# Recurrence of an encoder layer: backward units off TensorE's diagonal, units in turn, a second copy of their factors, and two loads moved to GpSimd

## The chip, the cores and the metric

The kernel runs on one core of one Trainium2 chip. The metric is the device time of one execution in microseconds (us), lower is better; the median of several runs is compared. A profile of one further execution gives what each engine did and when.

## The reference, cut to what matters

One encoder layer over 1024 tokens of width 1024: a mixer of three head groups (neighbourhood attention, RWKV-7 recurrence, cross-attention into a memory), an output projection, and a mixture of experts. The change touches the recurrence. It has 4 heads of width 64 and runs once forward and once backward, and the two results are added:

```python
def step(state, inp):
    r_t, w_t, k_t, v_t, kk_t, a_t = inp
    sa = jnp.einsum('bhvk,bhk->bhv', state, -kk_t)
    state = (state * w_t[:, :, None, :]
             + sa[..., None] * (kk_t * a_t)[:, :, None, :]
             + v_t[..., None] * k_t[:, :, None, :])
    return state, jnp.einsum('bhvk,bhk->bhv', state, r_t)
...
for d, (lw, la, rev) in enumerate(((lw_f, la_f, False), (lw_b, la_b, True))):
    ...
    ys.append(wkv7_scan(rh, heads(decay), heads(kd), vh, kk, heads(a), rev))
y = ys[0] + ys[1]
```

## The kernel before, in words

Everything is float32. The stages follow each other on the core: `projection` (up to about 404 us of the profile), `attention` (to about 530), `scan` (530 to 657, the recurrence), `rwkv_out` and `out_projection_router`, and `experts`.

**Chunks and units.** The recurrence takes 64 tokens (a chunk) at a time, in 16 steps (`NCH`). Inside a chunk the work is products of 64 x 64 matrices. A unit is a direction d (0 forward, 1 backward) with a pair p of heads; `UNITS` (L133) lists the four as (0,0), (0,1), (1,0), (1,1). The two heads of a pair lie on partitions 0-63 and 64-127 (`HEADS`, L1140). Every product is issued once per head, and in the kernel before it reads partitions p0:p1 and writes the same partitions of PSUM: head 0 uses the quadrant of TensorE's array from rows 0-63 to columns 0-63, head 1 the one from rows 64-127 to columns 64-127, so both lie on the diagonal. A forward unit takes chunk i in step i, a backward unit chunk 15-i (`step_chunk`, L138).

**Data.** Four factors per unit and chunk (128 x 4 x 64) were stored to DRAM by the projection (`p_dram`). `load_products` (L1124) brings them back, two transfers of 256 KB a chunk, into one of three slots of `s.units`. `load_inverses` (L1131) brings 32 x 32 blocks in eight transfers of 8 KB into one of four slots of `s.ring`. The first two chunks are loaded at the head of the attention stage (L953 to L957).

**SP's queue in the recurrence** (L1180 to L1206): for chunk i from 2 on, wait until y of step i-3 is summed, issue the two product loads, wait for u of step i-4, issue the eight inverse loads, then half a row block of `w_out` or of x (256 KB, L1185 and L1188), wait for the low products of step i-2, and issue the other half. There are 32 such pieces in all; out weights first, x after them. They are read by the stages behind the recurrence.

**TensorE's order in one step i** is written out by hand (L1227 to L1276):

- w (L1236, L1238): for each unit, state product and value product, 4 products a unit. Waits: masked factors, the unit's state (`s_out`), and that y of the step before was read (`y_out`).
- factors of unit 0 for step i+1: `products(i + 1, 0)`, four products of 128 columns (L1218) and four of 64 (L1222).
- FIRST (L1247), inverse times w, 2 products a unit; then `products(i + 1, 1)`.
- LOW (L1255); then `products(i + 1, 2)`.
- U (L1263); then `products(i + 1, 3)`.
- state and y (L1272, L1275), 10 products a unit.

**Round trips.** ScalarE copies w out of PSUM (L1376, `w_out`), with the scaling of the state (L1374) ahead of it for each unit; it copies FIRST (L1379) and U (L1382). VectorE masks the factors of a unit for the next step (L1285, `masked`, one operation of 128 x 384), adds LOW and w (L1334), updates the state (L1342) and stores or adds y (L1345, L1347). VectorE's order in a step: statistics of finished chunks (L1290 to L1321, only in the second half of the steps), masks 0 and 1, the four L1334, masks 2 and 3, then the state and y of each unit. Each product waits for the copy of its own unit.

**GpSimd** does nothing in this stage before the change.

**Attention, for comparison.** L1006 multiplies 64 x 64 blocks with 176 to 276 columns; for R = 0 the two products of a pair lie on the diagonal, for R = 1 off it (`slot`, L926: `return h if R == 0 else 1 - h`, and the output starts at `slot(R, h) * HALF_P`). L1019 turns blocks of 64 x 64: both products of a pair go to the same column side, and the side changes with every block (`o0 = a % 2 * HALF_P`).

**Elsewhere.** L152 is a plain DMA issued by GpSimd early in the kernel, L311 (`products<-pj_unit`) another one of 2 MB. `exponents` (L555) writes `s.ec`, the decay of a unit over a chunk, indexed by unit.

## Time and profile before

| what | us |
|---|---|
| runs of the kernel before | 1293.48, 1293.91, 1298.71 |
| their median | 1293.91 |
| the profiled execution's own time | 1293.44 |
| its span, first to last instruction | 1291.7 |
| TensorE busy in the span | 1182.1 (92%) |
| VectorE, ScalarE, GpSimd busy | 549.6, 307.8, 201.4 |

How to read it: a busy TensorE is one with a matmul in flight. Matmuls are pipelined, so the duration of a single record (0.22 us for 64 columns) is longer than the pace at which they start; paces are read from starts, and a float32 matmul shows as two records. In a timeline, "x16" means sixteen records in a row merged into one line: its time is from the first start to the last end. "PEclk" is the granted clock of TensorE, 1.00 being full speed. The wait "issue" is time in which an engine waited for nothing that the profile shows.

### The profile page before, as it was taken

What the parts mean: (1) busy time and instruction counts of PE and PEld (TensorE: products, weight loads), DVE (VectorE), ACT (ScalarE), POOL (GpSimd) and SP (SyncE); (2) the same over time, 40 slices, a digit from 0 to 9 for tenths busy, and PEclk for the clock granted to TensorE, in tenths of its full rate; (3) what the DMA queues carried; (4) which work ended last, traced back from release to release, by engine and by line L of the source; (5) the groups of instructions that cost most, each with busy time, mean ns of one, the idle gap of its engine ahead of it and who ended that gap; (6) DMA issues with size and microseconds to landing.
All of it is one profiled execution on the core that took longest, in us unless ns stands there. A gap on an engine that the chain in (4) does not pass through costs nothing. (4 is left out here: it accounts for less than half of the span.)

```text
span 1291.7 us, 24045 instructions
## 1 busy us (share of the span) xinstructions
PE 1182.1 (92%) x9806; PEld 662.1 (51%) x9806; DVE 549.6 (43%) x1308; ACT 307.8 (24%) x788; POOL 201.4 (16%) x248
## 2 busy tenths in 40 slices
PE   6999999999997988999999998399999999998783
PEld 5534444444444666899964555144444444444442
DVE  4358355999693554556744345111211111111010
ACT  5153116322303666433421122000000000000000
POOL 0201310300001333000000012301012423330121
PEclk9989999999998999999999998599999999999987
DMA  8411531322204623255406414339989898989990
GB/s 313 108 27 47 176 73 47 123 72 99 49 33 116 156 87 102 66 152 149 141 27 250 176 65 168 111 146 357 373 338 378 331 381 330 381 322 391 396 349 25
DMA packets 110884, 240.00 MB, mean 186 GB/s; under 512 B 36532, under 2 KB 71812, under 8 KB 105400
## 3 DMA queue, kind: packets, MB, share of 16 engines
q1 hardware_dynamic: 94168, 190.15, 41.2%
q0 software_dynamic: 16608, 48.33, 10.8%
q8 instruction: 77, 1.26, 0.4%
q14 instruction: 31, 0.25, 0.1%
...
## 5 line engine op out<-in xcount | busy, mean ns | idle before, releaser
L501 PE MATMUL pj_ps<-hT,pj_w 128*128 128x512 f32 x576 | 254.1, 597 | 0.0
L501 PEld LDWEIGHTS pj_ps<-hT,pj_w 128*128 128x128 f32 x576 | 108.3, 191 | 136.1 <-issue 135.5
L1395 PE MATMUL ps_out<-w_out,mixT 128*128 128x512 f32 x256 | 112.3, 594 | 2.1 <-PEq L2274 1.8
L2014 PE MATMUL ex_py<-wd,ex_hT 128*128 128x512 f32 x256 | 112.6, 593 | 1.0 <-DVE proj L2140 1.0
L2171 DVE TENSOR_TENSOR ex_hid<-ex_pu,ex_sg 128x512 f32<-128x512 f32 x16 | 11.1, 692 | 205.8 <-PE ex_pu L2034 205.8
L2098 ACT ACTIVATE ex_sg<-ex_pg 128x512 f32<-128x512 f32 x16 | 9.6, 597 | 318.1 <-PE ex_pg L2026 318.1
L711 DVE RECIPROCAL mixT<-mixT 128x1024 f32<-128x1024 f32 (+1 forms) x11 | 68.9, 6262 | 24.1 <-ACT mixT L631 19.1
L1395 PEld LDWEIGHTS ps_out<-w_out,mixT 128*128 128x128 f32 x256 | 47.9, 190 | 59.5 <-issue 59.4
L2014 PEld LDWEIGHTS ex_py<-wd,ex_hT 128*128 128x128 f32 x256 | 47.5, 190 | 55.3 <-issue 54.0
L1580 POOL DMA_INDIRECT slot_tokens<-op_entry,op_slot x16 | 15.5, 971 | 289.2 <-DVE op_slot L1708 285.5
L2140 DVE SCALAR_TENSOR_TENSOR proj<-ex_py,idx,proj 128x1024 f32<-128x1024 f32 x16 | 20.5, 1284 | 92.4 <-PE ex_py L2014 92.4
L2026 PE MATMUL ex_pg<-proj 128*128 128x512 f32 x128 | 58.1, 607 | 1.3 <-DVE proj L2133 1.3
L2026 PE MATMUL ex_pg<-mixT,proj 128*128 128x512 f32 x128 | 56.3, 593 | 1.3 <-DVE proj L2133 1.3
L2034 PE MATMUL ex_pu<-mixT,proj 128*128 128x512 f32 x128 | 56.3, 592 | 0.0
L2034 PE MATMUL ex_pu<-proj 128*128 128x512 f32 x128 | 56.3, 592 | 0.0
L505 PE MATMUL pj_ps<-proj,hT 128*128 128x512 f32 x128 | 55.5, 594 | 0.0
L1922 POOL DMA_INDIRECT out<-proj,idx x16 | 16.4, 1023 | 245.2 <-DVE proj L2140 245.2
L1285 DVE TENSOR_TENSOR wd<-sc_ps,cst 128x384 f32<-128x384 f32 x64 | 35.7, 557 | 31.1 <-PE sc_ps L1222 29.8
L1218 PE MATMUL sc_ps<-proj 64*64 64x128 f32 x512 | 40.9, 270 | 1.0 <-PEq L1177 1.0
L2026 PEld LDWEIGHTS ex_pg<-proj 128*128 128x128 f32 x128 | 24.9, 195 | 32.9 <-issue 31.2
L2026 PEld LDWEIGHTS ex_pg<-mixT,proj 128*128 128x128 f32 x128 | 24.2, 190 | 31.7 <-issue 30.1
L505 PEld LDWEIGHTS pj_ps<-proj,hT 128*128 128x128 f32 x128 | 24.2, 190 | 30.5 <-issue 30.5
...
## 6 DMA issues: line engine op xcount, KB each, us to landing
wd<-in_moe_w_down SPq DMA_DIRECT2D x21, 2048.0 KB, 9.9
proj<-in_moe_w_gate SPq DMA_DIRECT2D x11, 2048.0 KB, 14.7
proj<-in_moe_w_up SPq DMA_DIRECT2D x11, 2048.0 KB, 20.3
mixT<-in_moe_w_gate SPq DMA_DIRECT2D x10, 2048.0 KB, 15.6
mixT<-in_moe_w_up SPq DMA_DIRECT2D x10, 2048.0 KB
...
products<-pj_unit POOLq DMA_DIRECT2D x4, 2048.0 KB, 9.9
proj<-products SPq DMA_DIRECT2D x32, 256.0 KB, 3.5
```

The source lines that it names most:

```text
L501: mm = pe.matmul(ps[:, t % 2, half, :], w_tile(t)[:, n, :], s.hT[:, n, half * 512:(half + 1) * 512], start=(n == 0), stop=(n == KD - 1))
L505: mm = pe.matmul(ps[:, t % 2, half, :], s.hT[:, n, b * P:(b + 1) * P], w_v[:, n, :], start=(n == 0), stop=(n == KD - 1))
L711: then(dve.reciprocal(std[:, 0:ln], std[:, 0:ln]))
L1218: pe.matmul(ps[p0:p1, n, 0, m * P:(m + 1) * P].rearrange("p (f t) -> p f t", f=2), f[p0:p1, n, 2 + m, :], f[p0:p1, n, 0:2, :], start=True, ...
L1285: dve.tensor_tensor(lm[:, i % 2, n, :, :].rearrange("p f c -> p (f c)"), ps[:, n, 0, 0:6 * HD], s.l_mask[UNITS[n][0]], ALU.mult).then_inc( ...
L1395: mm = pe.matmul(s.ps_out[:, t % 2, half * 512:(half + 1) * 512], s.mixT[:, k, t * P:(t + 1) * P], s.w_out[:, k, half * 512:(half + 1) * 5 ...
L1580: pool.indirect_dma_start(out=s.tok_dram, out_offset=bass.IndirectOffsetOnAxis(ap=slot[:, k, t:t + 1], axis=0), in_=entry[:, t, k, :], in_ ...
L1922: pool.indirect_dma_start(out=rows, out_offset=bass.IndirectOffsetOnAxis(ap=s.idx[:, e, ROW_WRITE:ROW_WRITE + 1], axis=0), in_=y[:, e % 2, ...
L2014: mm = pe.matmul(py[:, half, :], hT[:, j, :], wd[e % 2][:, j, half * 512:(half + 1) * 512], start=(j == 0), stop=(j == KF - 1))
L2026: mm = pe.matmul(pg[:, :], xT[:, u, j, :], wg[u][:, j, :], start=(j == 0), stop=(j == KD - 1))
L2034: mm = pe.matmul(pu[:, :], xT[:, u, j, :], wu[u][:, j, :], start=(j == 0), stop=(j == KD - 1))
L2140: dve.scalar_tensor_tensor(out=y[:, e % 2, :], in0=py[:, :, :].rearrange("p a n -> p (a n)"), scalar=weight[:, e:e + 1], in1=acc[:, e % 2, ...
```

## The change

- `UNITS` is ordered by pair first: (0,0), (1,0), (0,1), (1,1), so that units 2p and 2p+1 are the forward and the backward unit of pair p. The places of factors, inverses and `s.ec` follow.
- A backward unit's w, FIRST, LOW and U products go off the diagonal: they read partitions p0:p1 and write the opposite half. The inverses of backward units are therefore stored in the opposite half. Their state and y products stay on the diagonal.
- The factors of backward units from chunk 2 on are multiplied from a second copy, `s.crossed`, in which the heads are swapped, so that these products lie off the diagonal and land where they did before. GpSimd loads it, two transfers of 128 KB a chunk (`load_crossed`), into one of two slots; TensorE waits for it before the first product of the chunk.
- On TensorE, w alternates between the two units of a pair, and the factors are split in two: `products(i + 1, p)` (128 columns) and `turn_factors(i + 1, p)` (64 columns), both for the two units of a pair. Pair 0 has both parts ahead of FIRST, pair 1 the first part behind FIRST and the second behind LOW. Nothing stands between U and state and y any more.
- The 32 pieces of `w_out` and x are issued by GpSimd in place of SP, with the same waits.

One thing is not in the cut below: two semaphores, `crossed_in0` and `crossed_in1`, are added in `hybrid_layer`.

```diff
@@ -130,7 +130,7 @@
 S_PROD = 0
 S_R, S_K, S_V, S_LW, S_LA, S_LG = (C_RW + n for n in (0, 2, 4, 6, 7, 8))
 S_BONUS = (S_R, S_R + 1)
-UNITS = [(d, p) for d in range(2) for p in range(RW_PAIRS)]
+UNITS = [(d, p) for p in range(RW_PAIRS) for d in range(2)]
 HALVES = [(h, half) for h in range(2) for half in range(2)]
 SIDE = 32
 
@@ -553,12 +553,11 @@
                     .then_inc(taken, 1)
 
             def exponents(d, p):
-                n = 2 * d + p
                 act.wait_ge(cum_ready, 2 * p + d + 1)
                 incl = lw[d] if d else cum[d]
                 act.activation(unit[d][:, :, 0, :], unit[d][:, :, 0, :], ACT.Exp, scale=-DECAY)
                 act.activation(unit[d][:, :, 1, :], chunks(incl), ACT.Exp, scale=-DECAY)
-                act.activation(s.ec[:, n, :], chunks(cum[d])[:, :, CHUNK - 1], ACT.Exp, scale=-DECAY).then_inc(exped_part, 1)
+                act.activation(s.ec[:, 2 * p + d, :], chunks(cum[d])[:, :, CHUNK - 1], ACT.Exp, scale=-DECAY).then_inc(exped_part, 1)
                 act.wait_ge(exped_part, 2 * p + d + 1)
                 act.activation(cum[d], incl, ACT.Exp, scale=DECAY).then_inc(exped, 1)
 
@@ -1121,20 +1120,33 @@
                     act.activation(ptb[:, k % 2, :, 0:cols], ps_t[:, :, 0:cols], ACT.Copy).then_inc(pt_ready, 1)
 
 
+def opposite(p0, d):
+
+    return (p0, p0 + HD) if d == 0 else (HD - p0, P - p0)
+
+
 def load_products(sp, s, i):
 
     for d in range(2):
         src = bass.AP(s.p_dram.tensor, (2 * d * NCH + step_chunk(i, d)) * P * 4 * CHUNK, [[4 * CHUNK, P], [NCH * P * 4 * CHUNK, 2], [1, 4 * CHUNK]])
-        sp.dma_start(s.units[i % 3][:, 2 * d:2 * d + 2, :, :].rearrange("p n f t -> p n (f t)"), src).then_inc(s.unit_in[i % 3], 16)
+        sp.dma_start(s.units[i % 3][:, d::2, :, :].rearrange("p n f t -> p n (f t)"), src).then_inc(s.unit_in[i % 3], 16)
+
+
+def load_crossed(pool, s, i):
+
+    for p0, p1 in HEADS:
+        src = bass.AP(s.p_dram.tensor, ((2 * NCH + step_chunk(i, 1)) * P + HD - p0) * 4 * CHUNK, [[4 * CHUNK, HD], [NCH * P * 4 * CHUNK, 2], [1, 4 * CHUNK]])
+        pool.dma_start(s.crossed[p0:p1, i % 2, :, :, :].rearrange("p n f t -> p n (f t)"), src).then_inc(s.crossed_in[i % 2], 16)
 
 
 def load_inverses(sp, s, i):
 
-    for q, (h, half) in enumerate(HALVES):
+    for h, half in HALVES:
         for d in range(2):
             matrix = ((d * 2 + h) * NCH + step_chunk(i, d)) * 2 + half
             src = bass.AP(s.t_dram.tensor, matrix * SIDE * SIDE, [[SIDE, SIDE], [P * SIDE * SIDE, 2], [1, SIDE]])
-            sp.dma_start(s.ring[q * SIDE:(q + 1) * SIDE, i % 4, 2 * d:2 * d + 2, half * SIDE:(half + 1) * SIDE], src).then_inc(s.ring_in[i % 4], 16)
+            r0 = opposite(h * HD, d)[0] + half * SIDE
+            sp.dma_start(s.ring[r0:r0 + SIDE, i % 4, d::2, half * SIDE:(half + 1) * SIDE], src).then_inc(s.ring_in[i % 4], 16)
 
 
 HEADS = [(0, HD), (HD, P)]
@@ -1162,6 +1174,7 @@
         wu, st, stp, sq = (room[:, a * HD:b * HD] for a, b in ((0, 4 * NU), (4 * NU, 5 * NU), (5 * NU, 6 * NU), (6 * NU, 6 * NU + 4 * RW_PAIRS)))
         wu = wu.rearrange("p (n f v) -> p n f v", n=NU, f=4)
         st, stp = (t.rearrange("p (n v) -> p n v", n=NU) for t in (st, stp))
+        s.crossed = room[:, 2048:3072].rearrange("p (u n f t) -> p u n f t", u=2, n=RW_PAIRS, f=4)
         sq = s.sq = sq.rearrange("p (b a n v) -> p b a n v", b=2, a=2, n=RW_PAIRS)
         moment = s.moment
         ps = c.enter_context(nc.psum_tensor("sc_ps", [P, NU, 2, 512], F32))
@@ -1179,20 +1192,6 @@
 
         @block.sync
         def _(sp):
-            def load_piece(n):
-                k, half = n // 2, slice(n % 2 * 512, n % 2 * 512 + 512)
-                if k < KD:
-                    sp.dma_start(s.w_out[:, k, half], s.inp["w_out"][k * P:(k + 1) * P, half]).then_inc(s.w_out_in, 16)
-                else:
-                    t = k - KD
-                    sp.dma_start(s.x1[:, t, half], s.inp["x"][t * P:(t + 1) * P, half]).then_inc(s.x1_in[t // 2], 16)
-
-            def load_pieces(i):
-                load_piece(2 * (i - 2))
-                if i >= 3:
-                    sp.wait_ge(low_sum, NU * (i - 1))
-                load_piece(2 * (i - 2) + 1)
-
             for i in range(2, NCH):
                 if i >= 3:
                     sp.wait_ge(y_sum, NU * (i - 2))
@@ -1200,70 +1199,108 @@
                 if i >= 4:
                     sp.wait_ge(u_sum, NU * (i - 3))
                 load_inverses(sp, s, i)
-                load_pieces(i)
-            for i in range(NCH, NCH + 2):
-                sp.wait_ge(y_sum, NU * (i - 2))
-                load_pieces(i)
+
+        @block.gpsimd
+        def _(pool):
+            def load_piece(n):
+                k, half = n // 2, slice(n % 2 * 512, n % 2 * 512 + 512)
+                if k < KD:
+                    pool.dma_start(s.w_out[:, k, half], s.inp["w_out"][k * P:(k + 1) * P, half]).then_inc(s.w_out_in, 16)
+                else:
+                    t = k - KD
+                    pool.dma_start(s.x1[:, t, half], s.inp["x"][t * P:(t + 1) * P, half]).then_inc(s.x1_in[t // 2], 16)
+
+            for i in range(2, NCH + 2):
+                if i >= 3:
+                    pool.wait_ge(y_sum, NU * (i - 2))
+                if i < NCH:
+                    load_crossed(pool, s, i)
+                load_piece(2 * (i - 2))
+                if i >= 3:
+                    pool.wait_ge(low_sum, NU * min(i - 1, NCH))
+                load_piece(2 * (i - 2) + 1)
 
         @block.tensor
         def _(pe):
-            def products(i, n):
-                if n == 0:
+            def factors(i, n):
+                d, p = UNITS[n]
+                crossed = d == 1 and i >= 2
+                f = s.crossed[:, i % 2, p, :, :] if crossed else s.units[i % 3][:, n, :, :]
+                return f, [(p0, opposite(p0, crossed)) for p0, p1 in HEADS]
+
+            def products(i, p):
+                if p == 0:
                     pe.wait_ge(s.unit_in[i % 3], 32 * (i // 3 + 1))
-                f = s.units[i % 3]
-                if i:
-                    pe.wait_ge(masked, (i - 1) * NU + n + 1)
-                for m in range(2):
-                    for p0, p1 in HEADS:
-                        pe.matmul(ps[p0:p1, n, 0, m * P:(m + 1) * P].rearrange("p (f t) -> p f t", f=2), f[p0:p1, n, 2 + m, :], f[p0:p1, n, 0:2, :],
-                                  start=True, stop=True)
-                for m in range(2):
-                    for p0, p1 in HEADS:
-                        mm = pe.matmul(ps[p0:p1, n, 0, 2 * P + m * HD:2 * P + (m + 1) * HD], f[p0:p1, n, 2 + m, :], s.fold[p0:p1, :], start=True, stop=True)
-                mm.then_inc(prods, 1)
-
-            for n in range(NU):
-                products(0, n)
+                    if i >= 2:
+                        pe.wait_ge(s.crossed_in[i % 2], 32 * (i // 2))
+                for n in (2 * p, 2 * p + 1):
+                    f, sides = factors(i, n)
+                    if i:
+                        pe.wait_ge(masked, (i - 1) * NU + n + 1)
+                    for m in range(2):
+                        for p0, (o0, o1) in sides:
+                            pe.matmul(ps[o0:o1, n, 0, m * P:(m + 1) * P].rearrange("p (f t) -> p f t", f=2), f[p0:p0 + HD, 2 + m, :], f[p0:p0 + HD, 0:2, :],
+                                      start=True, stop=True)
+
+            def turn_factors(i, p):
+                for n in (2 * p, 2 * p + 1):
+                    f, sides = factors(i, n)
+                    for m in range(2):
+                        for p0, (o0, o1) in sides:
+                            mm = pe.matmul(ps[o0:o1, n, 0, 2 * P + m * HD:2 * P + (m + 1) * HD], f[p0:p0 + HD, 2 + m, :], s.fold[p0:p0 + HD, :], start=True, stop=True)
+                    mm.then_inc(prods, 1)
+
+            for p in range(RW_PAIRS):
+                products(0, p)
+                turn_factors(0, p)
             for i in range(NCH):
                 f, t_inv, b = s.units[i % 3], s.ring[:, i % 4], i % 2
-                for n, (d, p) in enumerate(UNITS):
-                    at, ch = i * NU + n, step_chunk(i, d)
-                    pe.wait_ge(masked, at + 1)
-                    pe.wait_ge(s_out, at + 1)
-                    if i:
-                        pe.wait_ge(y_out, at - NU + 1)
-                    for p0, p1 in HEADS:
-                        pe.matmul(ps[p0:p1, n, 1, W:W + HD], f[p0:p1, n, 0, :], st[p0:p1, n, :], start=True, stop=False)
-                    for p0, p1 in HEADS:
-                        mm = pe.matmul(ps[p0:p1, n, 1, W:W + HD], lm[p0:p1, b, n, 2, :], vt[p0:p1, p, ch, :], start=False, stop=True)
-                    mm.then_inc(w_sum, 1)
+                for p in range(RW_PAIRS):
+                    two = (2 * p, 2 * p + 1)
+                    for n in two:
+                        at, d = i * NU + n, UNITS[n][0]
+                        pe.wait_ge(masked, at + 1)
+                        pe.wait_ge(s_out, at + 1)
+                        if i:
+                            pe.wait_ge(y_out, at - NU + 1)
+                        for p0, p1 in HEADS:
+                            o0, o1 = opposite(p0, d)
+                            pe.matmul(ps[o0:o1, n, 1, W:W + HD], f[p0:p1, n, 0, :], st[p0:p1, n, :], start=True, stop=False)
+                    for n in two:
+                        d = UNITS[n][0]
+                        for p0, p1 in HEADS:
+                            o0, o1 = opposite(p0, d)
+                            mm = pe.matmul(ps[o0:o1, n, 1, W:W + HD], lm[p0:p1, b, n, 2, :], vt[p0:p1, p, step_chunk(i, d), :], start=False, stop=True)
+                        mm.then_inc(w_sum, 1)
                 if i + 1 < NCH:
                     products(i + 1, 0)
+                    turn_factors(i + 1, 0)
                 pe.wait_ge(s.ring_in[i % 4], 128 * (i // 4 + 1))
-                for n in range(NU):
+                for n, (d, p) in enumerate(UNITS):
                     at = i * NU + n
                     pe.wait_ge(w_out, at + 1)
                     for p0, p1 in HEADS:
-                        mm = pe.matmul(ps[p0:p1, n, 1, FIRST:FIRST + HD], t_inv[p0:p1, n, :], wu[p0:p1, n, 0, :], start=True, stop=True)
+                        o0, o1 = opposite(p0, d)
+                        mm = pe.matmul(ps[o0:o1, n, 1, FIRST:FIRST + HD], t_inv[p0:p1, n, :], wu[p0:p1, n, 0, :], start=True, stop=True)
                     mm.then_inc(first_sum, 1)
                 if i + 1 < NCH:
                     products(i + 1, 1)
-                for n in range(NU):
+                for n, (d, p) in enumerate(UNITS):
                     at = i * NU + n
                     pe.wait_ge(first_out, at + 1)
                     for p0, p1 in HEADS:
-                        mm = pe.matmul(ps[p0:p1, n, 1, LOW:LOW + HD], lm[p0:p1, b, n, 0, :], wu[p0:p1, n, 1, :], start=True, stop=True)
+                        o0, o1 = opposite(p0, d)
+                        mm = pe.matmul(ps[o0:o1, n, 1, LOW:LOW + HD], lm[p0:p1, b, n, 0, :], wu[p0:p1, n, 1, :], start=True, stop=True)
                     mm.then_inc(low_sum, 1)
                 if i + 1 < NCH:
-                    products(i + 1, 2)
-                for n in range(NU):
+                    turn_factors(i + 1, 1)
+                for n, (d, p) in enumerate(UNITS):
                     at = i * NU + n
                     pe.wait_ge(low_out, at + 1)
                     for p0, p1 in HEADS:
-                        mm = pe.matmul(ps[p0:p1, n, 1, U:U + HD], t_inv[p0:p1, n, :], wu[p0:p1, n, 2, :], start=True, stop=True)
+                        o0, o1 = opposite(p0, d)
+                        mm = pe.matmul(ps[o0:o1, n, 1, U:U + HD], t_inv[p0:p1, n, :], wu[p0:p1, n, 2, :], start=True, stop=True)
                     mm.then_inc(u_sum, 1)
-                if i + 1 < NCH:
-                    products(i + 1, 3)
                 for n, (d, p) in enumerate(UNITS):
                     at, ch = i * NU + n, step_chunk(i, d)
                     pe.wait_ge(u_out, at + 1)
```

## Rows read from the trace of the kernel before

**Rows 1.** Stretches: us; busy time (count) by engine; clock, DMA share, GB/s.

```profile
core 0: us, PE busy (x) PEld busy (x) DVE busy (x) ACT busy (x) POOL busy (x), PEclk, DMA share, GB/s
530.00:657.00 127.00, 121.64 (x3584) 120.26 (x3584) 81.01 (x294) 48.98 (x270) 0.00 (x0) 1.00 0.45 135
595.00:650.00 55.00, 53.49 (x1601) 53.20 (x1597) 39.68 (x146) 23.50 (x124) 0.00 (x0) 1.00 0.47 144
...
831.00:1180.00 349.00, 346.43 (x939) 162.91 (x940) 54.44 (x64) 17.48 (x32) 81.28 (x113) 0.99 0.85 331
```

**Rows 2.** Timeline, TensorE, first step and the one from 540.81: start, us, engine, line.

```profile
533.27 0.31 PE L1236 MATMUL sc_ps<-wd,proj 64*64 64x64 f32 x4
...
540.81 0.28 PE L1236 MATMUL sc_ps<-wd,proj 64*64 64x64 f32 x4
...
541.59 0.33 PE L1236 MATMUL sc_ps<-wd,proj 64*64 64x64 f32 x4
...
541.84 0.64 PE L1218 MATMUL sc_ps<-proj 64*64 64x128 f32 x8
...
542.51 0.66 PE L1247 MATMUL sc_ps<-wd,proj 64*64 64x64 f32 x16
...
545.92 0.31 PE L1272 MATMUL sc_ps<-wd 64*64 64x64 f32 x4
...
548.26 0.31 PE L1236 MATMUL sc_ps<-wd,proj 64*64 64x64 f32 x4
```

**Rows 3.** Timeline, all engines, the last step, which has no factor products.

```profile
649.75 0.31 PE L1236 MATMUL sc_ps<-wd,proj 64*64 64x64 f32 x4
...
649.98 0.28 DVE L1342 SCALAR_TENSOR_TENSOR wd<-sc_ps,ec,wd 128x64 f32<-128x64 f32 x1 [0.17 <-PE sc_ps L1275]
...
650.32 0.17 DVE L1310 RECIPROCAL moment<-moment 128x4 f32<-128x4 f32 x1
...
651.26 0.23 ACT L1376 ACTIVATE wd<-sc_ps 128x64 f32<-128x64 f32 x1
...
651.70 0.82 PE L1255 MATMUL sc_ps<-wd 64*64 64x64 f32 x16
652.04 0.75 DVE L1334 TENSOR_TENSOR wd<-sc_ps,wd 128x64 f32<-128x64 f32 x4
...
652.36 0.82 PE L1263 MATMUL sc_ps<-wd,proj 64*64 64x64 f32 x16
...
653.02 0.28 PE L1272 MATMUL sc_ps<-wd 64*64 64x64 f32 x4
```

**Rows 4.** Waits of TensorE, 533 to 655: line, what for, us in total, times, longest.

```profile
PE sc_ps L1275 <- issue: 1.4, 1, 1.4
```

**Rows 5.** Timeline, TensorE, part of the attention stage.

```profile
479.30 0.46 PE L1006 MATMUL at_ps_s<-proj 64*64 64x253 f32 x2
...
479.45 0.63 PE L1006 MATMUL at_ps_s<-proj 64*64 64x253 f32 x6
479.95 0.80 PE L1019 MATMUL at_ps_t<-at_diag,at_pr 64*64 64x64 f32 x36
```

**Rows 6.** Groups by line, VectorE, 530 to 656: count, busy us, mean ns, idle before.

```profile
L1285 DVE TENSOR_TENSOR wd<-sc_ps,cst 128x384 f32<-128x384 f32 x64 | 35.7, 557 | 31.1 <-PE sc_ps L1222 29.8
```

**Rows 7.** Groups by line, GpSimd, 40 to 52 us.

```profile
L152 POOL DMA_DIRECT2D bias<-in_neg_fill x16 | 8.2, 541 | 41.8 <-DVE proj L798 41.8
```

**Rows 8.** DMA issues, whole run: queue, count, KB each, median us to landing.

```profile
products<-pj_unit POOLq DMA_DIRECT2D x4, 2048.0 KB, 9.9
...
w_out<-in_w_out SPq DMA_DIRECT2D x16, 256.0 KB, 3.0
...
bias<-in_neg_fill POOLq DMA_DIRECT2D x4, 126.5 KB, 3.3
```

**Rows 9.** Timeline of SP's DMA issues in the step from 540.81.

```profile
541.02 1.08 SPq L1128 DMA_DIRECT2D proj<-products  x2
542.14 4.65 SPq L1137 DMA_DIRECT2D proj<-inverses  x8
546.83 0.90 SPq L1185 DMA_DIRECT2D w_out<-in_w_out  x2
```

1 line of the change is left out of this document (added).

## The prediction, made before the changed kernel was run

> **What bounds the kernel now.** I read the stretches first. The recurrence (`scan`) runs from 530 to 657 us with TensorE busy for 121.6 of 127 us, VectorE 81, ScalarE 49, GpSimd 0, at full clock [rows 1]. The experts behind it are bound by TensorE as well, 346.4 of 349 us [rows 1]. So what the recurrence saves, the whole run saves.
>
> Then one step, on TensorE's timeline [rows 2]. S is the start of L1236. A clean step is 7.45 us long (540.81 to 548.26), with no gap: w products S+0 to 1.03; L1218 and L1222 of unit 0 to 1.70 (0.67); L1247 (0.47); unit 1 (0.67); L1255 (0.47); unit 2; L1263; unit 3; then state and y (L1272, L1275) from S+5.11 for 2.34. The first step starts at 533.27 and the last at 649.75 [rows 2, 3]: 15 steps of 7.77 on average, so about 4.7 us are stalls, the largest of which the waits put down to "issue" [rows 4]. I leave them as they are.
>
> What does a small product cost? The sixteen L1247 records last 0.66, the last one 0.22: 15 gaps in 0.44, 29 ns each. A float32 product of 64 columns is two records (8 products, 16 records), and two products run side by side: head 0 in the quadrant from rows 0-63 to columns 0-63, head 1 in the other one on the diagonal. So a pair of products costs two slots of 58 ns; L1218, with 128 columns, costs slots of 109 ns (0.67 less four slots of 58, over 4).
>
> **Part 1: backward units off the diagonal, two units in turn.** Attention has that pattern already. L1019 changes the column side with every pair: 36 records, 35 gaps in 0.80 - 0.22 = 0.58 us, 17 ns each [rows 5], over three in a slot. L1006 does one pair on the diagonal, then one off it: two records at 479.30, the other six only from 479.45 [rows 5]. I read from this that records start in program order: the second pair's first record waits until the first pair's second may start, and then both run. The rule: n pairs cost 2n slots, minus one for each change between diagonal (D) and off (O).
>
> The Trainium skill (TensorEngine Tiling (Array Packing), Key Properties) says more: the four 64x64 tiles operate independently. The trace does not bear that out for L1006, whose second pair has its quadrants free at 479.30 and waits. What it would give is rival 3.
>
> The new step by my rule:
> - w: units 0 and 1 alternate. Unit 3 still waits for the state of the step before: its L1236 starts at S+0.78 today where the pace gives S+0.70 [rows 2], because its L1342 starts only 0.23 after S [rows 3]. New: S+0.79, two more products at 0.06 each, the next D at S+0.97. Gain 0.06.
> - products and turn_factors of units 0 and 1 (each D D O O): 8 slots of 109 and 8 of 58 are 1.34; less one of 109 and three of 58: 1.05 with the overlap into L1247, which starts 1.00 later, at S+1.97. ScalarE's last w copy ends at S+1.74 (651.49 against 649.75 [rows 3]), so nothing waits.
> - L1247, D O D O: 0.23. Bound above: 0.47, if the wait ahead of each unit keeps it at today's pace.
> - products of units 2 and 3: 0.65. L1255 starts at S+2.86.
> - From here TensorE has too little to do. Today 0.67 of products hide every round trip; only the last step shows them bare: L1255 to L1263 0.66 through VectorE, L1263 to L1272 0.66 through ScalarE [rows 3]. New: L1255 (0.23) and turn_factors of units 2 and 3 (0.35) fit into the first, only L1263 (0.23) lies in the second. State and y start at S+2.86+1.32 = S+4.18.
> - state and y stay on the diagonal: 2.34. Step: 6.52.
>
> VectorE: from the tenth step on the statistics stand at the step's head, S+0.57 to 2.29 (650.32 to 652.04 [rows 3]); two masks of 0.56 [rows 6] come behind them, so the first L1334 is free at S+3.41, where its sum is there at S+3.20 (0.34 behind L1255 [rows 3]). That adds 0.2 in these steps at the most. The last two masks run to about S+4.9, ahead of the first L1342 at S+5.0. All of VectorE's work, 39.7 us in 55 [rows 1] or 5.4 a step, fits into 6.5. Here the skill has a rule that speaks against the change (the same page, PSUM Bottleneck): the copies out of PSUM do not speed up with the products. By it the step would end where the copies let it; the two bare trips are that effect, 0.5 us of idle TensorE a step, and the sum above has them already.
>
> I take 6.60 (6.52, 0.1 for VectorE on average, nothing more), bounds 6.45 and 6.85 (L1247 at its old pace, a little for the waits). Against 7.46 that is 0.86 a step (0.61 to 1.01). Fourteen steps (i = 1 to 14) have it: 12.0 us. Step 0 computes the factors of step 1, which are not crossed: its products stay D (1.34 and 0.87), w 0.97, L1247 0.23, then 1.32 and 2.34: 7.07 against 7.54, 0.4 us. The last step has no products, and the first products of all are D: 0.
>
> **Part 2: second copy.** GpSimd issues two transfers of 128 KB a step. It is idle in this stage [rows 1]; it issues a plain transfer in 0.54 us [rows 7], and one of 126.5 KB lands 3.3 us later [rows 8]. They are issued when y of step i-3 is summed, about 0.21 after S, as SP's loads are today (541.02 [rows 9]); both have landed at S+0.21+1.08+3.3 = S+4.6. TensorE's new wait needs them at the next step's S+0.97, 7.6 later; behind that wait stands all of TensorE's work. Slack 3.0 us: cost 0. As a condition: period at least landing + 0.3 us. The traffic of the stage, 135 GB/s at 0.45 of the DMA engines [rows 1], grows by 14 times 0.26 MB = 3.7 MB on 17, in 115 us instead of 127: about 0.6. If that cover goes, rival 4.
>
> **Part 3: out weights and x on GpSimd.** SP issues in a step two products (1.08), eight inverses (4.65) and two pieces (0.90) [rows 9], 6.6 of 7.45 us. With steps of 6.6 it would be at its limit; without the pieces it needs 5.7. So this part costs nothing and keeps part 1 whole. The 32 pieces stand behind the same counts as before; the last is asked for with the last L1255, 4 us before the stage ends, and they are read only in the stages behind. No crossed load stands behind a wait that ends later than its own. Placement of inverses, ec and units: same bytes, same count, 0.
>
> **Sum.** 12.0 + 0.4 = 12.4 us, against the profiled execution's 1293.4 (span 1291.7 and 1.7 around it): 1281.0. The median of the runs shown is 1293.9, 0.5 above it, inside their spread.
>
> **Rivals.** 0.5%, or 6.5 us, is about what a measurement of this kernel can tell from no change.
> 1. *Round trips and stalls eat half.* If L1247 keeps its pace (+0.23 a step) and waits and statistics cost 0.2 more, the step is 7.0: 6.7 us saved, 1287; with the stalls grown by 2 us, since TensorE takes its code faster, 1289. For: every unit has a wait of its own, L1019 has none. Against: nearly all these waits are met early. Chance 0.12.
> 2. *The order gives no overlap,* so the change doesn't do what it says. Then w 1.14, factors 1.34, L1247 0.47, factors 0.87, L1255 and turn_factors 0.94, a bare trip 0.66, 2.34: 7.76 a step, 4.2 us slower, 1298 (inside 0.5%). Against: [rows 5]. Chance 0.04.
> 3. *Quadrants fully independent:* factors 0.67 and 0.44 in place of 1.0 and 0.65, step about 6.0: 21 us saved, 1273. Chance 0.04.
> 4. *Slower: the crossed copies land late.* Place: TensorE, at the first product of each step from i = 1. With a landing of L the step becomes L + 0.3. It decides from L = 7.2 (gain gone); L = 8 gives 8.3 a step, 14 times 0.84 more than today, 1305. Bounds for L: 3.0 (SP's loads of w_out) and 9.9 (2 MB by GpSimd) [rows 8]. For: more DMA work, and a queue that stands idle beside SP's today. Against: the nearest row in size is the 3.3. Chance 0.05.
>
> **How the numbers follow.** My forecast has 0.75; its own range is 1278 to 1285.5 (1.01 and 0.61 a step, and 1 us of stalls either way). The range takes rival 1 in: 1277 to 1289. Outside stay rivals 2, 3 and 4 and tails of 0.06. Faster by over 0.5% (under 1287.4): 0.75 + 0.04 + 0.02 of rival 1 = 0.81. Within: 0.10 of rival 1 + 0.04 = 0.14. Slower: 0.05.
>
> **What would show it.** On TensorE's timeline: clean steps of 6.6 from the second on, the first 7.1; L1247's sixteen records in 0.45 rather than 0.66; L1255 to L1263 and L1263 to L1272 both 0.66 from start to start, the waits there ended by VectorE and ScalarE; state and y still 2.34. No wait of TensorE for a DMA. The stages behind unchanged, 12 us earlier. I am wrong if clean steps are over 6.9 or under 6.4, if TensorE waits for the crossed copy, or if its granted clock falls in the recurrence.

## The result and the profile after

The changed kernel takes 1305.6 us (median; 1302.2 to 1309.6) where the kernel before takes 1294.1 in the same comparison. The ratio is 1.008, interval 1.0063 to 1.0098: slower, by 8 to 13 us, where 1281.0 was forecast. The profiled execution of the changed kernel took 1298.1 us (span 1296.4), shorter than any ordinary run of it; its stages ahead of the recurrence ended 3.1 us sooner than in the profile of before (first product of the recurrence at 527.42 against 530.57). The stage in question shows the loss all the same: from its first product to the first product of the out projection it lasts 134.63 us, before 126.72. So it lost 7.9 us; the rest of the 11.5 between the medians no trace shows. From the first product of the out projection to the end of the span both kernels take the same 634.4 us, within 0.1. The medians here are those of fast runs; a single execution of e9 that took 2388 us is left out of them.

The stretches of the changed kernel, columns as in [rows 1]: 114 us inside the recurrence, and two stages behind it.

```profile
536.00:650.00 114.00, 89.01 (x3139) 83.70 (x3136) 66.78 (x255) 43.88 (x236) 31.76 (x54) 0.97 0.62 165
657.00:787.00 130.00, 124.67 (x537) 65.26 (x533) 50.94 (x146) 25.55 (x46) 3.97 (x4) 0.99 0.33 124
787.00:1290.00 503.00, 444.09 (x1508) 219.77 (x1506) 84.91 (x178) 28.43 (x55) 117.12 (x165) 0.94 0.79 307
```

In [rows 1] TensorE was busy for 96% of the recurrence. Now it is busy for 89.0 of 114 us, 78%. The DMA share is 0.62, as forecast. (The second line begins at a fixed time, while the stage it covers began later than before, at 662.05.)

Now one step. TensorE's timeline, the second step (i = 1), in which nothing goes wrong:

```profile
537.43 0.27 PE L1268 MATMUL sc_ps<-wd,proj 64*64 64x64 f32 x2
...
538.31 0.27 PE L1268 MATMUL sc_ps<-wd,proj 64*64 64x64 f32 x2 [0.25 <-DVE proj L1382]
538.32 0.27 PE L1273 MATMUL sc_ps<-proj,wd 64*64 64x64 f32 x2
...
538.53 0.33 PE L1242 MATMUL sc_ps<-proj 64*64 64x128 f32 x2
538.56 0.32 PE L1242 MATMUL sc_ps<-wd 64*64 64x128 f32 x2
538.66 0.31 PE L1242 MATMUL sc_ps<-proj 64*64 64x128 f32 x2
538.71 0.28 PE L1242 MATMUL sc_ps<-wd 64*64 64x128 f32 x2
...
538.99 0.27 PE L1250 MATMUL sc_ps<-cst,proj 64*64 64x64 f32 x3
539.04 0.26 PE L1250 MATMUL sc_ps<-cst,wd 64*64 64x64 f32 x2
...
539.22 0.22 PE L1284 MATMUL sc_ps<-wd,proj 64*64 64x64 f32 x1
...
539.89 0.61 PE L1293 MATMUL sc_ps<-wd 64*64 64x64 f32 x14
...
540.66 0.72 PE L1302 MATMUL sc_ps<-wd,proj 64*64 64x64 f32 x16
541.31 0.33 PE L1309 MATMUL sc_ps<-wd 64*64 64x64 f32 x4
...
543.59 0.27 PE L1268 MATMUL sc_ps<-wd,proj 64*64 64x64 f32 x2
```

From 537.43 to 543.59 are 6.16 us, against 7.45 of a clean step in [rows 2], and less than the 6.60 forecast. So the overlap is there, and more of it than expected. The clean step is the exception, though. The 15 steps from start to start take 8.10 us on average (7.39, 6.16, 10.07, 7.97, 8.00, 7.96, 8.99, 8.30, 7.51, 8.31, 7.84, 10.33, 7.33, 7.96, 7.39); before they took 7.77. What a step lost can be seen in the next one:

```profile
551.50 0.27 PE L1309 MATMUL sc_ps<-proj,wd 64*64 64x64 f32 x3 [2.72 <-issue]
551.61 0.22 PE L1312 MATMUL sc_ps<-wd,proj 64*64 64x64 f32 x1
551.61 0.22 PE L1309 MATMUL sc_ps<-proj,wd 64*64 64x64 f32 x1
```

TensorE stands for 2.72 us in the middle of the state products, which wait for nothing. The waits from 530 to 660 us, summed (engine, line, what ended the wait: us in total, times, longest; PE is the product, PEld the weight load ahead of it, so most of the idle time stands in both):

```profile
PEld sc_ps L1268 <- issue: 7.3, 16, 1.2
...
PE sc_ps L1309 <- issue: 7.0, 4, 2.7
PE sc_ps L1312 <- issue: 6.3, 5, 2.0
...
PE sc_ps L1250 <- issue: 2.7, 2, 1.7
...
PE sc_ps L1302 <- issue: 2.0, 1, 2.0
...
PE sc_ps L1293 <- issue: 1.7, 1, 1.7
PE sc_ps L1268 <- DVE proj L1382: 1.5, 6, 0.3
...
PE sc_ps L1302 <- DVE wd L1371: 0.4, 2, 0.2
```

Nearly all of it is "issue", and no line names a DMA: the crossed copies are always in time. Counted from product start to product start, there are 16 pauses of over 0.55 us with 25.3 us in all; before there were 4 with 4.1. They come at odd places (state, y, turn_factors, L1293, L1302), but not at random ones. The table, cut to nine of the sixteen, is worked out from the starts in the timeline; records are weight loads and products together.

```
first product after pause   pause   records since the pause before
551.50                      2.94    254
560.29                      1.83    506
569.16                      1.49    506
574.36                      1.90    250
583.18                      2.17    506
605.74                      0.96    250 (after one at 601.57)
610.57                      1.19    256
615.56                      1.91    250
648.35                      1.22    250
```

Every distance is about 250 records or twice that, and in one of the experiments (e11) it is 1768 twice, seven times that. A step has 448 such records, and the trace shows six semaphore instructions of TensorE beside them, 454 in all. With these counted in, each distance between two pauses of the changed kernel is exactly 256 or 512 instructions, and e11's long ones are 1792, seven times 256. So the pauses stand at the ends of equal blocks of TensorE's code, and the profile lists transfers of code beside the data. DMA queues and issues of the changed kernel, 530 to 655 us (queue: packets, MB, share of 16 engines; then us from issue to landing):

```profile
q0 software_dynamic: 3824, 11.80, 31.6%
q1 hardware_dynamic: 16162, 7.86, 26.7%
q8 instruction: 27, 0.44, 1.5%
...
proj<-products SPq DMA_DIRECT2D x26, 256.0 KB, 3.7
w_out<-in_w_out POOLq DMA_DIRECT2D x15, 256.0 KB, 4.7
...
wd<-products POOLq DMA_DIRECT2D x26, 128.0 KB, 4.4
proj<-inverses SPq DMA_DIRECT2D x109, 8.0 KB, 3.7
```

Queue q8 moves 0.44 MB in 27 packets, 16 KB each, and 15 steps of 454 instructions are 27 blocks of 256. A step thus needs 1.8 blocks of code. TensorE uses one up in 4.20 us at the old pace (7.44 x 256 / 454) and in 3.47 at the new one. The reading: it now reaches the end of a block before the next block is there.

The trace shows the wait itself, when the times of the single q8 transfers are laid beside the pauses. All 16 pauses of the changed kernel end 1.21 to 1.61 us after a q8 transfer has ended. (That of 551.50: the transfer ran from 549.03 to 550.16.) Only about 11% of TensorE's products in the stage start 1.2 to 1.7 us behind such an end, so this is no accident. Over all 18 kernels of this document there are 180 pauses; 170 lie whole blocks apart, at most one instruction off, and end 1.21 to 1.68 us after a q8 transfer; the other ten are all in e13. The transfer of a block is hardly longer than before, 1.12 us on average against 1.07. It starts later: 2.03 us behind the first record of the block in use, against 1.20.

Not all of the 7.9 us lies in the steps. The fifteen steps lost 5.0, the last step 0.65 (6.20 against 5.55 to its last product), and 2.3 lie behind it, where TensorE waits for the other engines to end the stage. First the line of the kernel before, then that of the changed one:

```profile
PE ps_out L1395 <- PEq L2274: 1.8, 1, 1.8
PE ps_out L1432 <- PEq L2312: 4.1, 1, 4.1
```

GpSimd is the last: the instruction DRAIN with which it ends the stage begins at the last piece of x and lasts 5.5 us. In every kernel here whose pieces stand on SP or behind the stage this wait is 1.8 us; with them on GpSimd it is 2.4 to 4.1 (in e6, where sixteen come at once, 19.4).

### The profile page after: what moved, and what is told of

Read it like the earlier page. It is cut to its first block and busy times, and to the rows that moved or that the text cites. A ratio compares the mean times of both kernels' runs of the same rounds, so it can differ in the third digit from the quotient of the medians.

```text
span 1296.4 us, 24073 instructions
## 1 busy us (share of the span) xinstructions
PE 1162.7 (90%) x9806; PEld 640.0 (49%) x9806; DVE 546.0 (42%) x1308; ACT 309.3 (24%) x788; POOL 237.2 (18%) x308
## 5 line engine op out<-in xcount | busy, mean ns | idle before, releaser
L1322 DVE TENSOR_TENSOR wd<-sc_ps,cst 128x384 f32<-128x384 f32 x64 | 32.6, 550 | 16.6 <-PE sc_ps L1250 16.6
L1072 DVE CUSTOM_DVE_ANT_0 at_ssb<-at_ps_s,at_table 128x253 f32<-128x253 f32 (+1 forms) x64 | 24.0, 408 | 34.9 <-issue 34.9
```

Of the source, the lines that this page charges most:

```text
L1072: dve.tensor_tensor_reduce(ssb[R][:, k % 2, 0:n], ps_s[:, k % 2, R, 0:n], table, -1.0, 3.0e38, ALU.add, ALU.min, nm[:, k % 2, R:R + 1]).th ...
L1322: dve.tensor_tensor(lm[:, i % 2, n, :, :].rearrange("p f c -> p (f c)"), ps[:, n, 0, 0:6 * HD], s.l_mask[UNITS[n][0]], ALU.mult).then_inc( ...
```

## The experiments

Table of the two kernels and all 16 experiments, read from the starts in each one's timeline: the stage as above, mean and shortest of the 15 steps, pauses over 0.55 us (count, sum), then the timed comparison. Each ratio is to runs of the kernel before in the same comparison, whose median was 1296.2 for e1 to e4, 1293.7 for e5 to e8, 1293.0 for e9 to e12 and 1296.2 for e13 to e16; so medians of different groups are compared by their ratios. The stage and the steps are those of one profiled execution. It can lie beside the median: that of the changed kernel took 7.5 us less, that of e7 8.5 us more. A difference of 0.2 us a step between two profiles is therefore not shown by them alone.

```
                        stage   mean  shortest  pauses    median us, ratio [interval]
before                 126.72   7.77  7.44      4,  4.1   1294.1
after                  134.63   8.10  6.16     16, 25.3   1305.6, 1.008  [1.0063, 1.0098]
e1_pieces_sp           140.13   8.66  7.05     14, 27.4   1305.6, 1.006  [1.0034, 1.0085]
e2_no_copy             127.72   7.76  7.12      6,  8.0   1297.6, 1.0001 [0.9983, 1.0019]
e3_before_pool_pieces  130.58   7.92  7.44      6,  6.9   1299.6, 1.0022 [0.9999, 1.0045]
e4_all_diagonal        134.77   8.14  7.71      6,  4.8   1306.6, 1.0067 [1.0039, 1.0095]
e5_few_copies          128.08   7.75  6.17     14, 19.8   1325.0, 1.0253 [1.0207, 1.0298], with another result
e6_x_late              147.99   8.01  6.11     15, 20.3   1317.6, 1.0189 [1.0151, 1.0227]
e7_copy_unused         137.37   8.32  7.12     12, 14.9   1301.6, 1.0059 [1.0036, 1.0082]
e8_before_split        149.93   9.24  8.50      8,  8.8   1315.9, 1.0178 [1.014,  1.0215]
e9_less_traffic        133.68   8.23  6.16     14, 23.5   1302.7, 1.0082 [1.0054, 1.011]
e10_less_no_copies     123.84   7.57  6.11     12, 17.4   1318.7, one execution, with another result
e11_less_plain         122.93   7.51  7.11      5,  4.7   1289.2, 0.9973 [0.9949, 0.9996]
e12_before_less        124.87   7.64  7.44      1,  0.6   1292.2, 0.9989 [0.997,  1.0007]
e13_copies_sp          131.81   8.09  6.11     16, 21.7   1299.0, 1.0023 [0.9994, 1.0052]
e14_copies_act         128.60   7.89  6.11     12, 18.7   1292.9, 0.998  [0.9953, 1.0007]
e15_gp_128             126.70   7.76  7.11      7,  8.0   1294.0, 0.9994 [0.9973, 1.0016]
e16_gp_64              131.75   8.10  7.12     12, 13.1   1298.0, 1.0028 [1.0006, 1.005]
```

### First group: which part does it

**e1**: the pieces of w_out and x go back to SP, with the loop that places them in the kernel before; the crossed copies stay with GpSimd. Of the edit, the call:

```diff
-                    pool.dma_start(s.w_out[:, k, half], ...)
+                    sp.dma_start(s.w_out[:, k, half], ...)
```

> The changed kernel with the 32 pieces of w_out and x back on SP's queue; the crossed copies stay on GpSimd. In the changed kernel TensorE stands idle 0.8 to 2.9 us in nearly every step for 'issue', about 28 us in all, where the kernel before has 4.7. Theory Q (its code blocks of 16 KB come late because they queue behind what GpSimd's queue has put before the DMA engines): two thirds of that queue's bytes go away, so the stalls fall to about 12 us and the time to about 1291. Theory R (TensorE takes its code too fast for the loading of code, whatever the data traffic does): stalls stay near 28 us, time 1303 to 1308, and a few us more if SP with twelve issues a step becomes late.

Measured 8.66 a step with 14 pauses, 27.4 us, all at the ends of blocks. Two thirds fewer bytes on GpSimd's queue do not help.

**e2**: the second copy is gone, and with it the off-diagonal products that need it; w and L1284, L1293 and L1302 stay off the diagonal, units in turn. The wait for the copy goes too.

```diff
-                crossed = d == 1 and i >= 2
+                crossed = False
...
-                if i < NCH:
-                    load_crossed(pool, s, i)
```

> The changed kernel without the second copy: the backward units' factors are multiplied on the diagonal from the first copy, so the clean step is 6.2 + 0.66 + 0.43 = 7.2 us; pieces stay on GpSimd. Theory Q: a third of GpSimd's bytes and no more goes away, stalls about 20 us, time about 1306. Theory R: TensorE takes its code at 3.6 us a block instead of 3.1, near the 3.7 of the kernel before, stalls 5 to 10 us, time about 1293.

Mean step 7.76, 6 pauses, 1.0001 of before. What the copies bring (7.12 to 6.16 in a clean step) is taken out, and the kernel is faster for it, by 8 us between the medians and 10 by the ratios (1.0001 against 1.008).

**e3**: the kernel before, with the pieces on GpSimd as in the change.

```diff
-            def load_pieces(i):
...
+            for i in range(2, NCH + 2):
+                if i >= 3:
+                    pool.wait_ge(y_sum, NU * (i - 2))
...
-                    sp.wait_ge(low_sum, NU * (i - 1))
+                    pool.wait_ge(low_sum, NU * min(i - 1, NCH))
```

> The kernel before with part 3 alone: pieces issued by GpSimd, everything else as before, clean step 7.45 us. Theory Q: stalls rise from 4.7 us to 12 or more, time 1301 or more. Theory R: nothing changes, 1294, stalls about 5 us.

7.92 against 7.77, ratio 1.0022 with an interval that touches 1: a small loss at most. In the changed kernel w_out's pieces land 4.7 us after their issue from GpSimd, before 3.0 from SP [rows 8].

**e4**: the change as it is, with its copies (loaded unswapped) and its queues, but every product on the diagonal.

```diff
-    return (p0, p0 + HD) if d == 0 else (HD - p0, P - p0)
+    return (p0, p0 + HD)
```

> The changed kernel with the same instructions, order, queues and bytes, but every product on the diagonal and the second copy loaded unswapped. Only TensorE's pace changes: no overlap of quadrants, clean step about 7.8 us, a code block in 3.9 us. Theory Q: the stalls stay, 25 us or more, time about 1318. Theory R: stalls at 5 us or less, time about 1298 (my rival 2).

This is the telling one. Its TensorE is slow (shortest step 7.71), it has only 6 pauses with 4.8 us, and its mean step is 8.14, the same as that of the change (8.10); the ratios agree as well, 1.0067 and 1.008. Its stretch:

```profile
536.00:650.00 114.00, 110.08 (x3133) 106.44 (x3132) 67.22 (x249) 42.56 (x234) 30.62 (x52) 1.00 0.62 167
```

3133 product records in 114 us against 3139 of the change: the same progress at 110.1 us of busy time as at 89.0. The overlap of the quadrants, worth 1.5 us in the shortest step (7.71 against 6.16), brings nothing here: what TensorE saves comes back as pauses.

### Second group: is it the rate at which the code is used

**e5**: copies for the chunks 2 and 3 alone. From chunk 4 on the backward factors in the second copy are stale, so half of the result is another one, and the tokens go to other experts; its total is of no use, and only the recurrence is read.

```diff
-                if i < NCH:
+                if i < 4:
...
-                        pe.wait_ge(s.crossed_in[i % 2], 32 * (i // 2))
+                        pe.wait_ge(s.crossed_in[i % 2], 32)
```

> The changed kernel, but the second copy is loaded for chunks 2 and 3 only and used for all later chunks (so the backward result from chunk 4 on is left wrong): the 12 other loads, 3.1 MB, are left out. TensorE's instructions and order are those of the changed kernel: 454 records a step, a block of 256 in 3.5 us at the clean step of 6.2. Theory R (rate: TensorE asks for its next block of code sooner than it comes): stalls stay at 22 us or more, time 1302 to 1307. Theory C (the copies' traffic is what delays the code): stalls fall to 10 us or less, time about 1287.

With a shortest step of 6.17 the mean is 7.75, and 14 pauses stay. e2, at 7.12, has 7.76.

**e6**: the sixteen pieces of x are issued after the last y.

```diff
+            pool.wait_ge(y_sum, NU * NCH)
+            for n in range(16, 32):
+                load_piece(n)
```

> The changed kernel with the 16 pieces of x (4.2 MB) issued only after the last y: the second half of the steps has no pieces, the first half has them as before. Theory R: steps 8 to 14 stall as much as steps 1 to 7, about 1.7 us each. A theory of traffic: the second half is clean, steps of 6.2 to 6.8, and about 10 us are gained in the stage (x then comes late for the out products, up to 8 us, so read the stage and not the total).

Steps 8 to 14, without x beside them, take 7.78, in the change 8.10; steps 1 to 7 8.32 and 8.21. So the steps without x gain 0.3 in these two profiles and are far from the 6.2 to 6.8 that traffic of the pieces alone would have given. The stage as a whole is longer (147.99), because its end now waits for GpSimd, for sixteen issues in a row (8.5 us) and its DRAIN: a cost of the experiment, not a finding.

**e7**: the copies are loaded and not used, `crossed = False` alone.

> The second copy is loaded and waited for, but the backward factors are multiplied on the diagonal from the first copy: it is the kernel without the copy (7.99 us of stalls in six, clean step 7.12) plus the copy's traffic of 3.7 MB. Theory R: like the kernel without the copy, stalls 5 to 10 us, time about 1298. Theory C: stalls 20 us or more, time 1308 or more.

Mean step 8.32 at a shortest of 7.12. Beside e2 (7.76, the same products, no copies) this is the price of the copies by themselves: 0.56 us a step in these two profiles. The ratios, 1.0059 and 1.0001, lie apart by more than their intervals, and by 7.5 us. The blocks of code start 2.02 us behind the first record of the block in use, in e2 1.72.

**e8**: the kernel before, each product of L1218 and L1222 in two halves of its columns: 34 blocks of code instead of 27, at the same columns. Of the edit, the part for L1218:

```diff
-                    for p0, p1 in HEADS:
-                        pe.matmul(ps[p0:p1, n, 0, m * P:(m + 1) * P].rearrange("p (f t) -> p f t", f=2), f[p0:p1, n, 2 + m, :], f[p0:p1, n, 0:2, :],
-                                  start=True, stop=True)
+                    for g in range(2):
+                        for p0, p1 in HEADS:
+                            pe.matmul(ps[p0:p1, n, 0, m * P + g * HD:m * P + (g + 1) * HD], f[p0:p1, n, 2 + m, :], f[p0:p1, n, g, :], start=True, stop=True)
```

> The kernel before, each factor product split in two of half the columns: the same arithmetic, the same transfers, all on SP, but 582 records of TensorE a step in place of 454. If the halves take half the time, the clean step stays at 7.5 us and a block of 256 records is used in 3.3 us, faster than in the changed kernel (3.5). Theory R: 20 us of stalls or more where the kernel before has 4, time 1312 or more. Theory C or Q: stalls as in the kernel before, time 1294 plus what the clean step grows by (0 to 0.5 us a step).

The experiment missed its aim in part, since TensorE itself became slower (shortest step 8.50; 7.5 was expected). Its timeline:

```profile
541.25 0.66 PE L1219 MATMUL sc_ps<-proj 64*64 64x64 f32 x16
541.71 0.64 PE L1224 MATMUL sc_ps<-cst,proj 64*64 64x32 f32 x16
542.15 0.69 PE L1249 MATMUL sc_ps<-wd,proj 64*64 64x64 f32 x16
```

Sixteen records of 32 columns last as long as sixteen of 64. Still, 582 instructions in 8.50 us use up a block in 3.74, faster than the 4.20 of the kernel before and slower than the 3.47 of the changed one, with the transfers of the kernel before. The pauses lie between the two as well: 8 with 8.8 us, where before there were 4 with 4.1. And on average a block took 4.06 us here (9.24 x 256 / 582), less than in any other kernel, so code can come faster than the 4.2 us a block of e11.

### Third group: which traffic

**e9**: the change with less traffic: one piece of w_out a step, on SP, and x loaded by SP in the stage behind; the copies stay on GpSimd.

```diff
-                load_piece(2 * (i - 2))
-                ...
-                load_piece(2 * (i - 2) + 1)
+                load_piece(i - 2)
...
+            for t in range(TT):
+                for h in range(2):
+                    ...
+                    sp.dma_start(s.x1[:, t, half], ...)
```

> The changed kernel with less traffic in the recurrence: w_out one piece a step on SP instead of two in the first half, x loaded by SP in the stage behind; the copies stay on GpSimd. Theory M, formed from the eight runs so far: the mean step is the larger of TensorE's own pace and of the time in which 1.77 blocks of code come, and the latter hangs on the traffic (7.75 to 7.9 us without the copies, 8.1 to 8.3 with them, whatever the clean step is between 6.2 and 7.8). Then 4.2 MB less must show as a mean step of 7.6 or less and a stage of 125 or less, time about 1292. Rival: code comes at a fixed rate whatever the traffic, mean step 8.1 as in the changed kernel, 1304.

8.23 a step, 1.0082: no gain at all, though 133 GB/s are moved in place of 165. The total of bytes alone isn't it.

**e10**: e9 with copies for the chunks 2 and 3 alone (the result is another one from chunk 4 on, as in e5).

> The one before, with the copies left out from chunk 4 on (the backward result is then wrong, and so is the routing of tokens: only the recurrence is to be read). Theory M: least traffic of all, TensorE's own pace 6.17, so the mean step shows the bare time of the code: below 7.3 us. Rival (fixed rate): 7.7 or more, as with few copies and all pieces.

7.57, with 12 pauses: 0.66 a step less than e9. It ran once.

**e11**: e9 without any copy, so with `crossed = False` and no wait for it.

> No copy (backward factors on the diagonal, clean step 7.12), w_out one piece a step and x behind the recurrence, all on SP. Theory M: the code keeps up with 7.12, mean step 7.2 to 7.4, stage 119 to 122, time about 1288: faster than both kernels. Rival (fixed rate): mean step 7.7, time 1293.

7.51 a step, and 1289.2 us where the kernel before took 1293.0 in the same comparison, ratio 0.9973 [0.9949, 0.9996]. It is the lowest ratio of all, though e12 and e14 lie within its interval.

**e12**: the kernel before with the w_out and x loads placed as in e9.

> The kernel before with the same placement of w_out and x and nothing else: its clean step is 7.45. Theory M: the stalls of 4 us go, mean step 7.5, time about 1290, so that the part of the gain that comes from the placement alone is known. Rival: 1294.

7.64 a step, 0.9989 [0.997, 1.0007]: perhaps a part of the gain of e11; its interval holds 1. The four kernels' stretches from 536 to 650 us; first e9:

```profile
536.00:650.00 114.00, 89.68 (x3076) 84.28 (x3073) 65.75 (x253) 42.77 (x230) 15.47 (x26) 0.94 0.52 133
```

e10, the same stretch:

```profile
536.00:650.00 114.00, 95.19 (x3374) 89.36 (x3370) 72.55 (x280) 47.87 (x258) 1.20 (x2) 0.99 0.39 110
```

e11:

```profile
536.00:650.00 114.00, 106.01 (x3396) 101.33 (x3391) 74.30 (x283) 47.34 (x258) 0.00 (x0) 1.00 0.38 107
```

e12:

```profile
536.00:650.00 114.00, 112.81 (x3346) 111.78 (x3344) 74.20 (x268) 45.50 (x252) 0.00 (x0) 1.00 0.40 107
```

Read the records, not the busy time. The last three make the same progress (3374, 3396, 3346) at 95, 106 and 113 us of busy TensorE. The first, the only one with copies all through, makes 9% less.

**e13** and **e14**: e9 with the copies on another queue, SP's behind load_products, and ScalarE's behind its U copies.

```diff
+                    load_crossed(sp, s, i)
```
```diff
+                if i + 3 < NCH:
+                    load_crossed(act, s, i + 3)
```

> As e9 (less traffic, full change), the copies issued by SP behind the product loads. Theory G (GpSimd's queue delays the code): mean step 7.5 to 7.7, stage 124 to 127, time about 1293, unless SP with 13 issues a step (6.1 us) becomes late for the inverses. Theory B (the copies' own transfers delay it, whoever issues them): mean step 8.1 to 8.3, 1304.

> As e9, the copies issued by ScalarE behind its copies of U, where it is idle. Theory G: mean step 7.5 to 7.7, time about 1292. Theory B: 8.1 to 8.3, 1304.

GpSimd 8.23, SP 8.09, ScalarE 7.89 a step. The last one's median is 1292.9, ratio 0.998 [0.9953, 1.0007], no more to be told from before, and below e9's 1.0082 by 0.0102, 13 us and more than both intervals. The queue isn't all that differs: ScalarE issues the copies behind U of a step, GpSimd behind y, and the moment alone was not tried.

e13 has to be read apart, for its TensorE waits for something else. Of its 16 pauses only six, with 5.7 us, stand at the ends of blocks. The other ten, with 16.0 us, stand at the first factor product of a step (L1229), which waits for the loads. From 550 to 577 us SP issues without a break, thirteen transfers a step in 7.7 to 9.6 us, and it is SP that sets the step: the limit at which the prediction saw SP in its part 3. TensorE's waits there, the first named "issue" and the second by its DMA:

```profile
PE sc_ps L1229 <- issue: 7.2, 8, 1.9
PE sc_ps L1229 <- DMA proj<-products: 6.8, 3, 3.2
```

Landings of the products and of the copies in e14:

```profile
proj<-products SPq DMA_DIRECT2D x26, 256.0 KB, 3.6
wd<-products ACTq DMA_DIRECT2D x26, 128.0 KB, 3.0
```

The same in e13:

```profile
proj<-products SPq DMA_DIRECT2D x26, 256.0 KB, 4.0
wd<-products SPq DMA_DIRECT2D x26, 128.0 KB, 3.9
```

Two loads in a row on SP land later than the same two on two queues.

**e15** and **e16**: e9 with `crossed = False`; GpSimd loads 2 x 128 KB a step that nothing uses, in e15 over all 128 partitions, in e16 over 64 as the crossed copy does.

```diff
-        src = bass.AP(s.p_dram.tensor, ((2 * NCH + step_chunk(i, 1)) * P + HD - p0) * 4 * CHUNK, [[4 * CHUNK, HD], [NCH * P * 4 * CHUNK, 2], [1, 4 * CHUNK]])
+        src = bass.AP(s.p_dram.tensor, ((2 + p) * NCH + step_chunk(i, 1)) * P * 4 * CHUNK, [[4 * CHUNK, P], [1, 4 * CHUNK]])
```

> As e11 (no use of a copy, own pace 7.12, mean step 7.51) plus two transfers a step by GpSimd of 128 KB each over all 128 partitions. Theory G and B: mean step 8.0 to 8.3, as with the copies. Theory S (it is the shape of 64 partitions): 7.5 to 7.7.

> The same with the copies as they are, two transfers to 64 partitions each. All three theories: mean step 8.0 to 8.3, time about 1300 (e7, with all pieces, had 8.32).

7.76 and 8.10, against 7.51 without (e11): the same bytes on the same queue cost 0.25 a step in one shape and 0.59 in the other, one profile each. The medians agree in order: 1294.0 and 1298.0. By the ratios, the 0.0055 between e11 and e16 and the 0.0034 between e15 and e16 are more than their intervals allow for, the latter barely; the 0.0021 between e11 and e15 is not.

### What follows

- The pauses are waits for code. That rests on their distances in instructions and on the q8 transfers that end just before each of them ends, in all 18 kernels.
- Two thirds of GpSimd's bytes are not the cause of the loss (e1). What the queue of the copies does is open: between GpSimd (e9) and ScalarE (e14) there is a clear difference, with another moment of issue beside it, and e13 doesn't test it, since SP's own issuing sets its step.
- That the pauses come from TensorE's rate is right for their number (16 at 6.16, 6 at 7.71) and of little use for the time. The mean step hardly depends on TensorE's own pace when the traffic is the same. With copies: 6.16, 7.12 and 7.71 give 8.10, 8.32 and 8.14. Without: 6.17 and 7.12 give 7.75 and 7.76; with the lighter placement 6.11, 7.11 and 7.44 give 7.57, 7.51 and 7.64. Roughly, the step lasts as long as the larger of TensorE's own pace and the time in which its 1.8 blocks of code come in. That time is no constant: e8 had a block in 4.06 us on average. As a forecast the rule (theory M of the expectations) was too hopeful each time: it asked for 7.6 or less in e9, under 7.3 in e10, 7.2 to 7.4 in e11 and 7.5 in e12, and the runs gave 8.23, 7.57, 7.51 and 7.64. e14 and e15, at 7.89 and 7.76, lie between what their theories allowed.
- The copies lengthen that time, by 0.25 to 0.66 us a step in the profiles. e7 against e2, the same products with and without unused copies, shows it clear of the noise. The total of bytes moved as such does not (e9).
- The Trainium skill (DMA: Bandwidth & Descriptors, Issuing engines are not separate DMA queues) says that all transfers run on the same 16 DMA engines, and that several issuing engines save only the time of issue. That the copies cost something on ScalarE's queue too (7.89 a step against 7.57 of e10, one profile each) agrees with the first half. The 13 us between e9 and e14 are more than one would look for by the second half; the runs do not say whether they come from the time of issue, its moment, or something else.
- What stays open: why a code transfer starts later (2.03 us against 1.20) when the copies run beside it, and why the 64-partition shape does more of it. No record shows what the transfer waits for.

## Why the prediction was wrong, point by point

- **The failed step** is "15 steps of 7.77 on average, so about 4.7 us are stalls ... I leave them as they are". All four of these stalls are waits for code, ending 1.37 to 1.47 us after a q8 transfer: the first sign of a limit just below the pace of that time. At 7.44 a step the code came almost always in time; at 6.16 it came late 16 times. The clean steps would have saved 18 us (14 times 1.29), and the pauses took 21 back (25.3 against 4.1). Rival 1 named the cause ("since TensorE takes its code faster") and priced it at 2 us.
- **Cost 0 for parts 2 and 3** was the second error, and it makes the kernel slower rather than equal. The cover was checked for the copies' own landing and for SP's issue, both rightly. Who else uses the DMA queues was not asked. Copies: 0.56 a step (e7 against e2), 8 us in 14 steps. That 7.9 is what the stage lost is chance, for its parts are others: 5.0 in the steps, 0.65 in the last one, and 2.3 behind it. These 2.3 belong to part 3, which said that the last piece is asked for 4 us before the stage ends and is read only later: nothing read it, but the end of the stage waited for GpSimd. Pieces on GpSimd inside the steps: 0.15 a step in one profile (e3), ratio 1.0022, unclear.
- **The clean step**: forecast 6.52 worked out and 6.60 taken, bounds 6.45 and 6.85; measured 6.16, as rival 3 had it (about 6.0). By parts, forecast and then measured: w 0.97 and 1.10 (0.25 of it is a wait for VectorE's L1382); factors of the first pair to L1284 1.00 and 0.69; L1284 to L1293 0.89 and 0.67; L1293 to L1302 0.66 and 0.77; L1302 to state 0.66 and 0.65; state and y 2.34 and 2.28. The rule that records start in program order was wrong here: in the timeline above, L1242 of the forward unit (proj) and of the backward unit (wd) start 0.03 to 0.05 apart, each in its own two quadrants, though all of the forward unit's stand first in the program. Why L1006 waited in [rows 5] no run shows. The Trainium skill (TensorEngine Tiling (Array Packing), Key Properties: the 64x64 tiles operate independently) was right, and the trace agrees: eight products of a unit pair plus the eight of their turns took 0.69 us, where one unit took 0.67 in [rows 2].
- **Rival 3** was right in its mechanism and wrong in its time, 1273, for the reason of the first point.
- **Rival 4** was right in its sign only. It had the copies hold up TensorE because they land late; they landed after 4.4 us, within the slack (it had set the limit at 7.2), and TensorE never waited for one. That its 1305 (for a landing of 8 us) is the measured time is chance.
- **Right**: the first step shorter, though by 0.15 in place of 0.47 (7.39, no pause in it; its w took 1.33 in place of 0.97), the sixteen records of L1284 in 0.49, the two bare trips within 0.11, state and y, DMA share near 0.6, no wait of TensorE for a DMA, the stages behind the same.
- **The sign to be watched** was named, "if its granted clock falls": 0.97 over the 114 us, which lies between the two levels of 1.2 and 2.4 GHz and close to the higher; 3% of 114 us are some 3.4 us at the most. The windows of the changed kernel show one of the dips, behind the pause of 2.23 us that ends at 625.29:

```profile
619.00:623.00 4.00, 3.65 (x137) 3.33 (x134) 3.93 (x16) 2.46 (x15) 2.36 (x4) 1.00 0.79 207
623.00:627.00 4.00, 1.99 (x42) 1.90 (x40) 0.80 (x3) 0.95 (x4) 0.00 (x0) 0.79 0.55 145
```

  It isn't what makes the step long: e4 has the full clock and the same 8.14.
